# Gathering 56 tokens an expert in place of 64, in a mixture-of-experts layer

## What was changed

An expert gets 56 slots in a round (`CAP`), and its place in `xg` and `pick_w` stays 64 wide (`SPAN`); the 8 columns between are filled with zeros once a layer, on VectorE and GpSimd. The gather's moving side is 224 columns in place of 256, for all of its products; the two results of a bank now lie next to each other. The up, down and add products and the transposes keep their shapes. The bound on the number of rounds rises from 4 to 5, which adds one operation on `rank` in each layer.

```diff
-CAP = 64
+CAP, SPAN = 56, 64
-MAX_ROUNDS = S // CAP
+MAX_ROUNDS = -(-S // CAP)
-        xg = keep("xg", [KD, QUAD * CAP])
+        xg = keep("xg", [KD, QUAD, SPAN])
-        pick_w = keep("pick_w", [T, QUAD, CAP])
+        pick_w = keep("pick_w", [T, QUAD, SPAN])
...
+        def xg_rows(g):
+            return xg[:, 2 * g:2 * g + 2].rearrange("p k e c -> p (k e) c")[:, :, 0:CAP]
+
+        def gathered_rows(g):
+            return bank[GATHER_BANK[g]][:, 0:2 * QUAD * CAP].rearrange("p (e c) -> p e c", c=CAP)
...
-                            o = bank[GATHER_BANK[g]][:, k * S:(k + 1) * S]
+                            o = bank[GATHER_BANK[g]][:, k * QUAD * CAP:(k + 1) * QUAD * CAP]
...
-                            mm = nc.tensor.matmul(bank[UP_BANK[X]][64 * e:64 * e + 64, :], xg[:, k, (2 * X + e) * CAP:(2 * X + e + 1) * CAP],
+                            mm = nc.tensor.matmul(bank[UP_BANK[X]][64 * e:64 * e + 64, :], xg[:, k, 2 * X + e],
...
-                    nc.scalar.activation(xg[:, 2 * g:2 * g + 2].rearrange("p k s -> p (k s)"), bank[GATHER_BANK[g]][:, :], ACT.Copy).then_inc(xg_act, 1)
+                    nc.scalar.activation(xg_rows(g), gathered_rows(g), ACT.Copy).then_inc(xg_act, 1)
...
+                g.memset(pick_w[:, :, :, CAP:SPAN].rearrange("p t e c -> p (t e) c"), 0.0)
...
-                        ins = g.tensor_tensor(pick_w[:, t], pick[:, t].bitcast(F32),
+                        ins = g.tensor_tensor(pick_w[:, t, :, 0:CAP], pick[:, t].bitcast(F32),
...
-                    v_.tensor_copy(xg[:, 2 * g:2 * g + 2].rearrange("p k s -> p (k s)"), bank[GATHER_BANK[g]][:, :]).then_inc(xg_dve, 1)
+                    v_.tensor_copy(xg_rows(g), gathered_rows(g)).then_inc(xg_dve, 1)
...
+                v_.memset(xg[:, :, :, CAP:SPAN].rearrange("p k e c -> p (k e) c"), 0.0)
```

More of the change, by code:

```diff
@@ L287, in trunk @@
         logit_ps, sig_t, biased_t, sc_tok_ps = sig("logit_ps", 1, 1), sig("sig_t", 1), sig("biased_t", 1), sig("sc_tok_ps", 1)
-        route, rank_ps = sig("route", 46), sig("rank_ps", 1)
+        route, rank_ps = sig("route", 47), sig("rank_ps", 1)
         rounds_ready = sig("rounds_ready", 1)
@@ L1451, in _ @@
                 v_.tensor_scalar(over[:, 0:MAX_ROUNDS - 1], tb("thresh"), most[:, 0:1], None, ALU.is_lt).then_inc(route.sem, 1)
-                dve.wait_ge(route.sem, route(l, 43))
+                dve.wait_ge(route.sem, route(l, 44))
                 v_.tensor_reduce(most[:], over[:, 0:MAX_ROUNDS - 1], AX.X, ALU.add).then_inc(route.sem, 1)
-                dve.wait_ge(route.sem, route(l, 44))
+                dve.wait_ge(route.sem, route(l, 45))
                 v_.tensor_scalar(rounds_i[:], most[:], 1.0, None, ALU.add).then_inc(rounds_ready.sem, 1)
@@ L1533, in _ @@
                     ins.then_inc(route.sem, 1)
-                    dve.wait_ge(route.sem, route(l, 45 + half))
+                    dve.wait_ge(route.sem, route(l, 46 + half))
                     for t in range(T):
```

## The computation

```python
def moe_ffn(x2, router_w, router_bias, w1, w3, w2, s_w1, s_w3, s_w2):
    scores = jax.nn.sigmoid((x2 @ router_w).astype(jnp.float32))
...
    _, top_e = lax.top_k(masked, TOP_K)                      # TOP_K = 8 of 64 experts
    sel = jnp.take_along_axis(scores, top_e, axis=1)
    gate_w = sel / sel.sum(-1, keepdims=True) * ROUTED_SCALE
...
    def run_block(args):
        e, tok, wt = args
        xb = x_pad[tok]
        hb = jax.nn.silu(xb @ w1[e]) * (xb @ w3[e])
        return (hb @ w2[e]) * wt[:, None]
```

## Baseline

| what | before |
|---|---|
| time, median of 3 (lowest to highest) | 1509.08 us (1508.49 to 1509.78) |
| profiled execution: its own time, its span | 1511.47 us, 1509.7 us |
| TensorE matmul busy | 1450.8 us, 96% of the span |
| TensorE: up products, L715 | x2048, 445.0 us |
| TensorE: down products, L725 | x1024, 227.2 us |
| TensorE: gather, L697 | x1024 in two groups, 126.9 and 123.9 us |
| chain that ended last: L715, L725, L697, L749 | 29%, 15%, 8%, 8% of the span |
| expert weights | 192 transfers of 2048 KB |
| the core reads, in the middle of each expert stage | 421 GB/s |
| granted TensorE clock in the expert stage | 1.00 |
| second layer, last quad: its first up product set is done, the second begins | 1473.49 us |
| second layer, last quad: its down products begin | 1485.39 us |

### Its profile

One profiled execution on the slowest core, in us unless ns is written; L12 is line 12 of the kernel. 1 busy time (PEld: TensorE's weight loads), 2 busy tenths in 40 slices (PEclk: granted clock), 3 DMA queues, 4 the chain that ended last, 5 costly groups with the idle time before them and its releaser, 6 DMA issues.

```text
span 1509.7 us, 22501 instructions
## 1 busy us (share of the span) xinstructions
PE 1450.8 (96%) x8538; PEld 940.8 (62%) x8538; DVE 631.4 (42%) x938; ACT 428.4 (28%) x612; POOL 264.9 (18%) x173
## 2 busy tenths in 40 slices
PE   5999999999999999999989999989999999999996
PEld 5998997554454455445479899965455445445543
DVE  5886645332223223222369775462223222322324
ACT  3465543021112112111243655521112111211211
POOL 2662442100000000000046434410000000000000
PEclk9999999999999999999989999999999999999998
DMA  7656675689999999999676567648999999999993
GB/s 243 228 170 209 217 258 223 265 353 420 420 421 421 421 421 421 421 420 419 244 229 203 179 198 240 220 195 334 399 420 419 421 421 421 421 421 420 421 419 124
DMA packets 132659, 495.93 MB, mean 329 GB/s; under 512 B 7160, under 2 KB 76136, under 8 KB 82920
## 3 DMA queue, kind: packets, MB, share of 16 engines
q1 hardware_dynamic: 131256, 494.03, 83.4%
q0 software_dynamic: 144, 0.79, 0.1%
q10 hardware_dynamic: 1184, 0.14, 0.1%
HBM read 493.88 MB, written 1.05 MB: 328 GB/s over the span
## 4 chain that ended last, share of the span: by engine, by line
PE 90%; DVE 5%; issue 2%; ACT 1%; DMA 0%; DVEq 0%; ACTq 0%
PE bank L715 29%; PE bank L725 15%; PE bank L697 8%; PE bank L749 8%; PE bank L461 8%; PE bank L462 8%; PE bank L463 8%; PE bank L654 1%; PE bank L681 1%; PE bank L735 1%; DVE recip_u L1273 1%; PE bank L740 1%; PE bank L648 1%; ACT whi L814 1%; DMA lam<-in_rg_lambda_dram 0%
## 5 line engine op out<-in xcount | busy, mean ns | idle before, releaser
L715 PE MATMUL bank<-weights,xg 128*64 128x512 f32 x2048 | 445.0, 592 | 0.0
L715 PEld LDWEIGHTS bank<-weights,xg 128*64 128x64 f32 x2048 | 146.9, 137 | 291.5 <-issue 291.2
L461 PE MATMUL bank<-xs_hi,wlo 128*128 128x256 f32 x768 | 220.1, 287 | 15.2 <-DVE xs_lo L1188 13.0
L318 POOL TENSOR_TENSOR wlo<-raw,whi 128x1024 fp32r<-128x1024 f32 x72 | 179.3, 2491 | 277.8 <-ACT whi L814 277.2
L725 PE MATMUL bank<-weights,m_ht 128*64 128x512 f32 x1024 | 227.2, 595 | 0.7 <-ACT m_ht L968 0.7
L462 PE MATMUL bank<-xs_lo,whi 128*128 128x256 f32 x768 | 216.2, 282 | 0.0
L463 PE MATMUL bank<-xs_hi,whi 128*128 128x256 f32 x768 | 216.1, 281 | 0.0
L814 ACT ACTIVATE whi<-raw 128x1024 fp32r<-128x1024 f32 x144 | 150.6, 1059 | 166.4 <-PE bank L463 125.9
L1080 POOL TENSOR_TENSOR pick_w<-pick,weight 128x256 f32<-128x256 f32 x64 | 37.9, 613 | 854.6 <-PE bank L740 838.0
L1489 DVE TENSOR_TENSOR m_t<-bank,m_sg 128x256 f32<-128x256 f32 x64 | 27.2, 425 | 354.3 <-ACT m_sg L964 354.3
L1484 DVE SCALAR_TENSOR_TENSOR y_lo<-bank,slot_gate,y_hi 128x512 fp32r<-128x512 f32 x128 | 96.1, 751 | 166.6 <-ACT y_hi L972 166.6
(11 more groups left out here) (231 smaller groups left out, 1707.5 us busy)
## 6 DMA issues: line engine op xcount, KB each, us to landing
weights<-in_exp_w_dram SPq DMA_DIRECT2D x192, 2048.0 KB, 17.8
raw<-in_w_in_dram SPq DMA_DIRECT2D x104, 512.0 KB, 4.7
raw<-in_w_branch_dram SPq DMA_DIRECT2D x24, 512.0 KB, 4.0
raw<-in_w_out_dram SPq DMA_DIRECT2D x16, 512.0 KB, 3.7
shw<-in_sh_w_dram SPq DMA_DIRECT2D x6, 1024.0 KB, 5.0
lnp<-in_ln_g_dram SPq DMA_DIRECT2D x4, 512.0 KB, 6.4
lnp<-in_ln_b_dram SPq DMA_DIRECT2D x4, 512.0 KB, 7.9
x_tok<-in_x_dram SPq DMA_DIRECT2D x2, 512.0 KB, 5.6
```

Of the source, the lines that this page charges most:

```text
L318: vec.tensor_tensor(wlo[:, s], raw[:, s], whi[:, s].bitcast(F32), ALU.subtract).then_inc(which.sem, 1)
L461: nc.tensor.matmul(o, a_lo, b_hi, start=start, stop=False, skip_group_check=True)
L715: mm = nc.tensor.matmul(bank[UP_BANK[X]][64 * e:64 * e + 64, :], xg[:, k, (2 * X + e) * CAP:(2 * X + e + 1) * CAP], slots[n % SLOTS][:, :, ...
```

## Measured

Change in run time: -0.7%.

| | before | changed |
|---|---|---|
| time, median (lowest to highest), us | 1509.23 (1508.49 to 1509.78), 4 runs | 1500.0 (1498.22 to 1501.21), 4 runs |
| ratio to before, 95% interval | | 0.993 (0.9917 to 0.9942) |
| profiled execution: time, span, us | 1511.47, 1509.7 | 1499.93, 1498.1 |

A forecast was written before the change was run, and what follows sets the result against it. It took TensorE to bound the expert stage, with weight transfers just keeping up. The gather's 10 us gain, 5 us a layer, less perhaps 1 us lost to weights, led to 1499.5 us, between 1495 and 1507.5.

The forecast's parts named there:

- the gather lies on the path: Expert stage: TensorE has no idle time to speak of, and the gather on its path is 8% of the span.
- a floor of 0.11 us: Gather products: loading 128x128 weights sets 0.11 us a record; columns alone would give 0.015 us each, at most 15 us.
- The term 0.010 us x 1024 = 10 us: Gather: each product goes from 0.12 to 0.11 us, over 1024 products 10 us, 5 us a layer.
- the rest of the change is off the path: Zero filling, the extra operation on ranks and the shorter copies are off the path; no time was put on them.
- The weights' reserve: Expert stage, weight transfers: 5 us of reserve meets 5 us of gain a layer, so it just holds.
- The expected loss of 1 us: Expert stage: with the weights' reserve just holding, perhaps 1 us of the gain is lost.
- The way to slower, plain float32 rate under 256 columns: Gather: fp32r products under 256 columns take 0.385 in place of 0.12 us, 271 us in all, 1780 us; chance 15%.
- The second round: Expert stage: some expert holds over 56 tokens, and a second round adds over 400 us a layer; chance 5%.

## Afterwards

### Why the prediction was right in its total and not in every step

The main cause of the measured gain of 9.2 us (ratio 0.993) is two things, of similar size. First, the gather products follow each other after 0.1117 us in place of 0.1198: with the products alone widened to 256 columns again, everything else as changed, each expert stage went from 462.4 back to 465.4 us, 6.0 us over both layers. Second, the change shortened a constant table and so moved the weight slots 32 bytes: the old kernel with its slots and the tiles behind them moved there, and no other change, ran at 0.9959 of its time (0.9945 to 0.9973), 5.9 us less. Ratios to before, and spans of the profiled executions:

| | gather 256 columns wide | gather 224 columns wide |
|---|---|---|
| slots in the old place | 1, 1509.7 us | 0.9948, 1502.5 us |
| slots 32 bytes back | 0.9959, 1503.0 us | 0.993, 1498.1 us |

The two single effects add up to 0.991, or 13.9 us of span, more than the 0.993 and 11.6 us measured together. A part of that is seen in the gathers: with 256 columns and the slots 32 bytes back they already have 0.1178 us, so the narrowing finds 6.1 ns a product there and not 8.2, 2.1 us less over 1024 products. In the profiled executions 6.9 of the 11.6 us are in the expert stages and 4.6 in the mixers.

- That the gather lies on the path: right. TensorE had no idle time there, and the stages shortened with it.
- That a floor of 0.11 us, put down to the weight load of 128x128, holds the products apart, so that the columns alone would promise too much: the floor is shown. The distance was 0.1129 us at 240 columns and 0.1117 at both 224 and 192, and the records of the transposes, with 128 moving columns, are 109 ns apart in the median. That it is the weight load which sets it is argued and not shown: no run changed the size of the stationary side. The Trainium skill, "TensorE: Matmul & The Clock Gate", section "LDWEIGHTS (loading the stationary operand)", gives columns / 1.2 ns for the load, whatever the number of rows, by our estimate from it 107 ns for 128 columns. The traces have 112 ns from one product to the next at 192 and 224 columns, 5 ns more.
- The term 0.010 us x 1024 = 10 us: over-sized. The floor was read as 0.110 us and is 0.1117; 0.0082 us x 1024 = 8.4 us. The stages show 6.9, since the add products (high and low results, 512 columns) got slower: the 16 of a quad take 3.81 us in place of 3.76, 1.6 us over 32 quads. Of that the old kernel with moved slots has about two thirds (3.79), and the changed kernel with its tiles moved back about half (3.78), so its cause isn't separated.
- That the rest of the change is off the path: this step failed. The zero fills, the extra operation and the copies are off it, but the table whose width follows `CAP` was not looked at. It moved the tiles behind it, and with the same products otherwise that was worth 4.7 us in the mixers at 224 columns (553.8 against 549.1 us) and 5.8 at 256 (553.8 against 547.9). These sums are uncertain by some 2 to 3 us: with a gather of 240 columns and the slots in the old place the mixers took 551.1. That the total came within 0.5 us of the 1499.5 predicted is luck: this missing term filled what the gather term lacked. With the tiles moved back, so with the predicted effect nearly alone, the ratio was 0.9948, a gain of 7.9 us on 1509.2. That too lies in the range predicted.
- The weights' reserve: right that it just holds. The last transfer ended 2.9 us before the last down products began, 4.5 us before the change, and no wait for weights appeared. The expected loss of 1 us didn't come: transfers ended 459.5 us after the stage's first gather, and 461.3 before. With half of the gather's products left out, 28 us less work a layer, a stage took 458.8 us, with 34.3 us of waits for weights. So about 3.5 us a layer are left for any further saving on TensorE.
- The way to slower, plain float32 rate under 256 columns: not so at 240, 224 or 192 columns, all three at 0.112 to 0.113 us. The second round: it didn't come; 1024 gather products ran, as before.

What stays open is why the place counts. It isn't the clock: the second mixer had 20.5 us at the 1.2 GHz level in all four of these profiled executions and took 279.0 us in the old kernel with its tiles 32 bytes on and 279.0 in the changed kernel moved back, but 275.9 in the old kernel with its slots 32 bytes back and 275.8 in the changed one. 32 bytes forward did nothing to the total (ratio 1.0, 0.999 to 1.0011), 32 bytes back sped up the mixers and a little the gathers, 96 forward sped up the gathers alone, so neither the address modulo 64 nor modulo 128 explains it. The products that changed most take one side, `xs_hi` or `xs_lo`, from ahead of the table, which never moved, and the other from behind it. Where both sides moved together (`br_hi` or `br_lo` with the split weights) 32 bytes back gave 0.5 ns and not 3.7. So the places of the two sides towards each other may count; no run tested that.

### What to carry to other kernels

When the moving side is made narrower, look first for the distance between products that have the same stationary shape and few columns: that floor, and not the column count alone, prices the change, and here the first 16 of 32 columns bought nearly all. A constant that sizes a table moves all tiles behind it, so a change of some tenths of a per cent should be compared with the old kernel at the new addresses, and the time should be split by stages: a gain in a stage that the change doesn't touch is the sign. And see what the next limit leaves, here 3.5 us a layer until the weights bind.

### What the hardware showed that was not expected

Matmuls of the same shape and type, 128x128 stationary and 256 columns, at a granted clock of 1.00, followed each other after 0.1137 to 0.120 us according to where their tiles lay, in steps of 32 bytes a partition:

| begin of the slots, against before | mid-mixer, `xs_hi` and `xs_lo` | gathers of 256 columns |
|---|---|---|
| 64 bytes back | 118.3 ns (one kernel) | |
| 32 bytes back | 113.7 ns (four kernels) | 117.8 ns (two kernels) |
| as before | 117.4 ns (three kernels) | 119.8 ns |
| 32 bytes on | 118.7 ns (one kernel) | 118.7 ns |
| 96 bytes on | 117.9 ns (one kernel) | 113.7 and 117.8 ns in turn |

The same place gave the same distance within 0.1 ns in kernels that differ in their gathers. At 224 columns the gathers had 111.7 and 111.6 ns in both places tried: at the floor the place no longer showed.

The Trainium skill, "TensorE: Matmul & The Clock Gate", section "Back-to-back issue gap", gives N / 2.4 + 2.5 ns for products by themselves, by our estimate from it 109 ns for 256 columns, and says that in a stream load and product together set it. The closest seen here is 113.7 ns, over 4 ns more than that formula, and the loosest 120; where they differ the measurement decides.

1024 gather products and 2304 mixer products pay this distance: 4 ns are 4 us for each thousand. Not all of it reaches the total: 2304 x 3.7 ns = 8.5 us, and the mixers became 4.6 to 5.8 us shorter.
